# Products of a zero block into an unused PSUM bank, between the links of the state chain

## The diff under test

A block `nil` of 128 x 512 zeros is set by GpSimd at the start of `states`. Where the pass has a `mid` tile and `pw` is not in use, three products of `nil` into `pw` stand in front of each link. `pw` counts as in use from its low-rank products to a new wait of TensorE for ScalarE's sigmoid, behind the merge `M`. A pass with an `early` tile has 13 such places, one without has 14.

```diff
+        nil = b.sb("nil", [P, HALF], F32R)
...
-        MEM_FIRST, MEM_DONE = 7, 28
+        MEM_FIRST, MEM_DONE = 8, 29
...
-                for t, v in ((head, 0.0), (idn, 0.0), (reset, 1.0)):
+                for t, v in ((head, 0.0), (idn, 0.0), (reset, 1.0), (nil.bitcast(F32), 0.0)):
                     ordered(lambda t=t, v=v: pool.memset(t[:, :], v))
...
+                def idle(n):
+
+                    for _ in range(n):
+                        pe.matmul(pw[:, :], nil[:, 0:P], nil[:, :], start=True, stop=True)
+
                 def body(i, early, mid, late, linked):
                     t = i + 2
                     left = iter(range(NPOS))
+                    free = [True]
 
                     def one_link():
+                        if free[0] and mid:
+                            idle(3)
                         if linked:
                             link(i - 1, next(left))
 
+                    after(pe, s["act"], A_N * (min(t, KT) - 1) + A_SG)
                     if late:
                         within("A", i, 0)
                         within("A", i, 1)
...
                         low_rank(t, 0, pw, w2, hid_w, "pw", True)
+                        free[0] = False
                     one_link()
                     if late:
                         merge(i, "M")
+                    if early:
+                        pe.wait_ge(s["act"], A_N * t + A_SG)
+                        free[0] = True
                     one_link()
```

## What the kernel has to compute

```python
def step(state, inp):
    r_t, w_t, k_t, v_t, a_t, b_t = inp
    sa = jnp.einsum('zbhij,zbhj->zbhi', state, a_t)
    state = (state * w_t[..., None, :]
             + sa[..., :, None] * b_t[..., None, :]
             + v_t[..., :, None] * k_t[..., None, :])
    y_t = jnp.einsum('zbhij,zbhj->zbhi', state, r_t)
    return state, y_t
```

## The kernel as it stood

| | before |
|---|---|
| median time | 2132.82 us (2126.13 to 2183.01, 3 runs) |
| profiled execution, its time | 2124.05 us |
| profiled execution, span of the slowest core | 2122.3 us |
| PE busy | 1745.2 us (82%) |
| DVE busy | 1011.3 us (48%) |
| ACT busy | 653.9 us (31%) |
| mean granted clock of TensorE, the cores | 0.851 to 0.857 |

### Profiler output for the unedited kernel

The page is one execution under the profiler, slowest core; times in us unless marked ns, Lnnn a source line. Parts: engine busy times, 40 slices in busy tenths (PEclk is TensorE's granted clock), DMA queues, the critical chain, the costliest instruction groups (busy, mean ns, idle before and its releaser), DMA issues. The chain is left out here.

```text
span 2122.3 us, 30167 instructions; the slowest of 8 cores (2104.8 to 2122.3 us)
## 1 busy us (share of the span) xinstructions
PE 1745.2 (82%) x12797; PEld 1444.2 (68%) x12797; DVE 1011.3 (48%) x1397; ACT 653.9 (31%) x1051; POOL 529.1 (25%) x364
## 2 busy tenths in 40 slices
PE   2986999999999999987588926688888863588698
PEld 1874877888888887866476725466666753588697
DVE  6455142333423334267878631544555527743454
ACT  4222221221222212134444402344444443112243
POOL 2144223322133221202325451111111106300000
PEclk9896999999999999998799956577777875559899
DMA  5041102220122101232222071011111101212794
GB/s 179 21 131 60 39 21 60 60 58 16 46 60 60 50 16 54 61 80 80 69 70 58 31 253 70 10 23 26 30 23 24 37 11 35 45 23 68 233 303 158
DMA packets 193063, 146.04 MB, mean 69 GB/s; under 512 B 91823, under 2 KB 173871, under 8 KB 192930
## 3 DMA queue, kind: packets, MB, share of 16 engines
q1 hardware_dynamic: 187634, 126.42, 21.1%
q0 software_dynamic: 5296, 17.71, 2.5%
HBM read 124.10 MB, written 19.99 MB: 68 GB/s over the span
## 5 line engine op out<-in xcount | busy, mean ns | idle before, releaser
L108 PE MATMUL f_up<-l_x_hi,f_w_hi 128*128 128x512 f32 x704 | 282.6, 401 | 17.1 <-DVE l_x_lo L907 9.0
L109 PE MATMUL f_up<-l_x_lo,f_w_hi 128*128 128x512 f32 x704 | 281.3, 400 | 0.0
L110 PE MATMUL f_up<-l_x_hi,f_w_lo 128*128 128x512 f32 x704 | 281.0, 399 | 0.0
L876 DVE SCALAR_TENSOR_TENSOR f_t<-f_up,l_taps,f_t 128x1023 f32<-128x1023 f32 x44 | 56.3, 1279 | 369.6 <-ACT f_t L730 369.6
L893 DVE TENSOR_TENSOR l_h<-f_dn,l_h 128x512 f32<-128x512 f32 x176 | 116.3, 685 | 120.2 <-PE f_dn L110 119.4
L108 PEld LDWEIGHTS f_up<-l_x_hi,f_w_hi 128*128 128x128 f32 x704 | 133.7, 190 | 55.4 <-POOL l_x_lo L811 10.9
L110 PEld LDWEIGHTS f_up<-l_x_hi,f_w_lo 128*128 128x128 f32 x704 | 134.0, 190 | 32.7
L109 PEld LDWEIGHTS f_up<-l_x_lo,f_w_hi 128*128 128x128 f32 x704 | 134.0, 190 | 31.7
L792 POOL TENSOR_TENSOR f_w_lo<-l_ff_w,f_w_hi 128x1024 fp32r<-128x1024 f32 x44 | 112.7, 2583 | 154.0 <-ACT f_w_hi L722 154.0
L108 PE MATMUL f_dn<-f_a_hi,f_wo_hi 128*128 128x512 f32 x352 | 139.7, 397 | 12.5 <-DVE f_a_lo L926 6.8
L730 ACT ACTIVATE f_t<-f_up,l_taps 128x1024 f32<-128x1024 f32 x44 | 52.6, 1205 | 287.0 <-PE f_up L110 287.0
(11 more groups left out here) (553 smaller groups left out, 3654.8 us busy)
## 6 DMA issues: line engine op xcount, KB each, us to landing
l_ff_w<-ffn_in SPq DMA_DIRECT2D x44, 512.0 KB, 5.7
l_ff_w<-ffn_in SPq DMA_DIRECT2D x22, 1024.0 KB, 13.7
f_wo<-ffn_out SPq DMA_DIRECT2D x11, 1024.0 KB, 5.3
l_ff_wo<-ffn_out SPq DMA_DIRECT2D x11, 1024.0 KB, 15.1
l_mix_w<-w_rkv SPq DMA_DIRECT2D x16, 512.0 KB, 4.1
fn_x<-fnet_fold SPq DMA_DIRECT2D x8, 512.0 KB, 5.0
fn_xr<-x_feat SPq DMA_DIRECT2D x8, 512.0 KB, 3.7
scr_h<-l_h SPq DMA_DIRECT2D x8, 512.0 KB, 3.8
```

The source lines that it names most:

```text
L108: pe.matmul(out, whi, xhi, start=first, stop=False)
L109: pe.matmul(out, whi, xlo, start=False, stop=False)
L110: return pe.matmul(out, wlo, xhi, start=False, stop=last)
L876: dve.scalar_tensor_tensor(t[u][i][:, 1:S], flat[:, 0:S - 1], c[:, bass.ds(k, 1), 0], t[u][i][:, 1:S], ALU.mult, ALU.add).then_inc(s_conv, 1)
```

## On the chip

Change in run time: +1.8%.

| | before | after |
|---|---|---|
| median time | 2131.55 us (2126.13 to 2183.01, 4 runs) | 2167.91 us (2162.57 to 2173.61, 4 runs) |
| ratio, 95% interval | | 1.018 (1.0138 to 1.0221) |
| profiled execution, its time | 2124.05 us | 2165.03 us |
| profiled execution, span of the slowest core | 2122.3 us | 2163.3 us |
| PE busy | 1745.2 us | 1811.2 us |

The clock went up, and the kernel got slower by 1.8%. In some executions the cores of one die show a lower granted clock and the time is longer; the ratios here leave these out, and the cores read are not among them. Two lines of the page after: TensorE's busy time, and the group of the zero products (line, engine, operation, count; busy us and mean ns; idle time before it).

The account below looks back on a forecast made before the run. TensorE's order of work was taken to bound the states loop; clock up would gain 15 us in all, clock down lose 65 to 80 us over seven tiles, and an expected mixture gave 2140 us, range 2108 to 2190.

Parts of the forecast that it names:

- TensorE's order of work sets the pace of the loop: States loop, 1313 to 1752 us: TensorE is busy 349 of 439 us and paces it, 50.7 us a tile.
- 1 to 3 of 10 us off for such a wait: Slow part of a tile: full clock returns at most 10 us; 7 to 9 credited, as a link waits for ScalarE's carry.
- The price of a group: Three products before a link: 0.7 us at full clock, 1.4 us at the lower level, from a spacing of 0.23 us.
- The return of the clock: Slow part of each tile, 23.1 us busy at clock 0.53: full clock would return 7 to 9 us a tile.
- if the clock stays up: Each tile: nine groups outside the waits cost 6.3 us; a tile gains about 2 us, 15 us in all.
- a mixture of such tiles: Loop's tiles: clock falls in some, as the 3.38 us wait is partly filled and the sigmoid wait gets no products; 2140 us.
- if it stays down, a tile loses 9 to 11 us: Each tile: four of nine groups cost 1.4 us; the loss is 65 to 80 us over seven tiles.
- both branches: Clock up in the tiles, 15 us gained in all, or clock down, 65 to 80 us lost over seven tiles.
- within 2%: Whole kernel: time within 2% of before, chance 0.70; faster by over 2% had 0.08, slower 0.22.
- The strongest other side: States loop: the filling keeps the full clock through nearly every tile and the time ends near 2112 us.

## Review

### Why the prediction was right in direction and short in size

**The cause of the outcome.** The kernel went from 2131.55 to 2167.91 us because the zero products take time in TensorE's own queue where TensorE sets the pace, and the clock returns little of it there. A pass of the loop carries one tile; it is read in three stretches, cut at its links, which are counted from 0: up to link 3, from link 3 to link 8, and from link 8 to the next pass. The five full passes went from 50.5 to 58.6 us each on the slowest core, 41 us in sum. With the products taken out and the added waits left in, the ratio to the kernel before was 0.9997 (0.997 to 1.0025). With products only in front of the last five links, where the granted clock was 1.00 before, it was 1.0124 (1.0099 to 1.0148); with products only in front of links 4, 5, 6 and 8, where the clock stayed low, 1.019 (1.0153 to 1.0226). With products only where TensorE waits, it was 0.984 (0.9812 to 0.9868).

**The path.** It was said that TensorE's order of work sets the pace of the loop. From link 4 to the end of a pass that is right: the five groups from link 9 on took 0.87 to 0.90 us each, 4.4 us in sum, and the stretch grew by 4.1. Ahead of link 3 it is right only in part. That link waits for a carry behind ScalarE's squares, which wait 3.81 us for VectorE; the prediction had taken 1 to 3 of 10 us off for such a wait.

**The price of a group.** Three products were put at 0.7 us at the full clock and 1.4 us at the lower one, from a spacing of 0.23 us in a stream of like products. Measured from a group's start to the link behind it, they took 0.9 us and 1.58 us. The single products of a group at the full clock (the one at 1504.12 us of the trace after) show where the rest is: the third starts 0.235 us behind the second, as in the stream, but the second 0.335 us behind the first, and the link 0.33 us behind the third. A group of three pays for both of its ends each time.

**The return of the clock: the step that failed.** The prediction credited 7 to 9 us a tile if the clock stays up, a gain of 2 us once the groups are paid, and a loss of 9 to 11 us if it stays down. It expected a mixture of such tiles, and 2140 us is about what two tiles of seven with the clock down would give by these prices (an estimate: 2 x 10 - 5 x 2 = 10 us more). It came the other way round: five tiles down and two up.

In each of the five full passes of the slowest core the clock was up until link 3 and down soon behind it. The stretch to link 3 gained 0.5 us, since most of it is VectorE's and ScalarE's work. From link 3 to link 8 the granted clock was 0.56 after and 0.50 before in the pass that was read (in two of the five it came back for some 3 us); its four groups took 1.32, 1.58, 1.56 and 0.91 us, 5.4 us in all, and the stretch grew by 4.4, so the clock returned 1.0 us. Together that is 1.5 us a pass in place of 7 to 9. The branch "if it stays down, a tile loses 9 to 11 us" was close to the 8.1 us measured.

In the two passes around the full ones the clock did stay up, 0.96 and 1.00 where it had been 0.71 and 0.74. What it returned there paid for their 27 groups and no more: 46.1 us beside 45.8, and 39.4 beside 39.6. That the groups are not free in these passes is shown by the products in front of links 4, 5, 6 and 8 alone, with which the clock stayed at 0.70 and 0.76 and the two passes took 52.0 and 42.9 us. What makes the clock fall behind link 3 in the full passes was not tried. The idling of 2.50 us that the group leaves ahead of that link is not all of it: with that wait filled down to 0.53 us the clock still fell, for a shorter time.

**Luck.** The measured time lies in the range of 2108 to 2190 us because the range spans both branches. The forecast of 2140 us was 8 us above the time before, and 36 us were measured. Of the chances, "within 2%" had 0.70; the interval of the ratio, 1.0138 to 1.0221, lies on both sides of that limit and doesn't decide it.

**The strongest other side.** A full clock through nearly every tile, with 2112 us, did not come about, but not because the clock is worth nothing. When the waits themselves were filled, the merge (56 small products) ran in 1.85 us instead of 3.25 and the kernel took 0.984 of the time before. The change had put only three products into a wait of more than 3 us, where 2.50 us of idling were left, none into the wait of 2.03 us between the halves of the low-rank product, and nine groups where there was no wait.

### What to carry to other kernels

Work that is put into an engine's queue only to hold up its clock took nearly its full time here where the engine had no wait (4.1 of 4.4 us, and 4.4 of 5.4 us), and paid where it stood in the engine's own waits (a ratio of 0.984); find these waits in the timeline first and size the filler to each of them. Ask of a stretch at a lower clock what ends it: where that is mostly other engines' work, a faster clock shortens only the part that they wait for (0.5 us of 12.3 here). And price small groups from a group's start to the next instruction, not from the spacing of a long stream.

### What the runs showed of the hardware that was not expected

A busy TensorE is not always one with the full clock. With products in front of links 4, 5, 6 and 8 alone, it worked from 1484.5 to 1500.0 us with hardly a gap, at the lower level throughout; the window is that of the slowest core.

```profile
1484.50:1500.00 15.50, 15.47 (x98) 0.50 0.13 20
```

And with the waits filled it fell within a pass in which no wait ahead of it was over 0.56 us:

```profile
1485.65:1499.20 13.55, 11.82 (x169) 1.00 0.13 19
1499.20:1509.00 9.80, 9.80 (x39) 0.51 0.16 28
```

The fall comes at 1499.4 us, behind the gram products; the 14 norm products of two columns (3.15 us) begin 0.2 us behind it. The Trainium skill ("TensorE: Matmul & The Clock Gate", Part 1) says that the clock is throttled by default and that activity releases it, and its table has two states, 1.2 and 2.4 GHz. The two levels agree with the cores read here (0.50 and 1.00, and windows between them that mix both). The Trainium skill says there too that the level is set by how busy TensorE has been of late. If the busy time of the profile is meant, these windows do not agree: 15.5 us of recorded work with zero products of full width among it left the clock at 0.50, and the measurement decides. What kept the level down there was not tried.
